# The halves of the probability rows are added on VectorE instead of GpSimd

### Which function is being tuned?

```python
def one_block(args):
    blk, qblk, kblk, vblk = args
    logits = jnp.einsum('bqkgd,bskd->bkgqs', qblk, kblk).astype(jnp.float32) * scale
    valid = in_band & (kj >= BLOCK - blk * BLOCK)
    logits = jnp.where(valid, logits, -jnp.inf)
    m = jnp.maximum(jnp.max(logits, axis=-1, keepdims=True), sink)
    p = jnp.exp(logits - m)
    denom = jnp.sum(p, axis=-1, keepdims=True) + jnp.exp(sink - m)
    probs = (p / denom).astype(vblk.dtype)
    return jnp.einsum('bkgqs,bskd->bqkgd', probs, vblk)
```

### What was edited?

The addition of the two halves moves from GpSimd to VectorE, into `denominators`, in front of the sum that gives the denominator. The semaphore `joined` is raised by VectorE. GpSimd's function `join` and its eight calls go.

```diff
@@ -943,6 +943,8 @@
             def denominators(u):
                 k = u % 2
                 dve.wait_ge(exp_done, u + 1)
+                nc.vector.tensor_add(prob[:, k, :, 0:P], prob[:, k, :, 0:P], prob[:, k, :, P:2 * P])\
+                    .then_inc(joined, 1)
                 nc.vector.tensor_add(denom[:, k, :], rowsum[:, k, :], sinkd[:, k, :]).then_inc(denom_ready, 1)
                 dve.wait_ge(denom_ready, u + 1)
                 nc.vector.reciprocal(rden[:, k, :], denom[:, k, :]).then_inc(rden_ready, 1)
@@ -1162,13 +1164,6 @@
-            def join(u):
-
-                k = u % 2
-                pool.wait_ge(exp_done, u + 1)
-                nc.gpsimd.tensor_tensor(prob[:, k, :, 0:P], prob[:, k, :, 0:P], prob[:, k, :, P:2 * P], ALU.add)\
-                    .then_inc(joined, 1)
-
             def output_left(t):
@@ -1186,8 +1181,6 @@
             value_steps()
-            for u in range(STEPS):
-                join(u)
             for t in range(TT):
                 output_left(t)
```

### What does the profiler show before the change?

The page is one execution under the profiler, slowest core; times in us unless marked ns, Lnnn a source line. Parts: engine busy times, 40 slices in busy tenths (PEclk is TensorE's granted clock), DMA queues, the critical chain, the costliest instruction groups (busy, mean ns, idle before and its releaser), DMA issues.

```text
span 297.1 us, 4352 instructions; the slowest of 8 cores (295.3 to 297.1 us)
## 1 busy us (share of the span) xinstructions
PE 287.8 (97%) x1625; PEld 250.6 (84%) x1625; DVE 240.7 (81%) x408; ACT 168.7 (57%) x294; POOL 20.3 (7%) x30
## 2 busy tenths in 40 slices
PE   5999999999999999999999999999999999999992
PEld 3879988879999999999998988887888888888881
DVE  1587768997999899999999999999998647746625
ACT  3577535546575848475676665854695444443420
POOL 1100040000020201010110101000000000000001
PEclk9999999999999999999999999999999999999999
DMA  6999652464636343334444444354448963363003
GB/s 127 349 316 288 204 174 110 164 261 145 202 120 244 143 141 142 143 142 143 149 151 176 151 176 164 128 183 141 141 159 289 285 258 145 146 218 130 2 0 141
DMA packets 8516, 51.22 MB, mean 172 GB/s; under 512 B 1328, under 2 KB 1456, under 8 KB 2864
## 3 DMA queue, kind: packets, MB, share of 16 engines
q1 hardware_dynamic: 8352, 50.95, 49.5%
q10 hardware_dynamic: 144, 0.00, 0.0%
HBM read 49.90 MB, written 1.05 MB: 171 GB/s over the span
## 4 chain that ended last, share of the span: by engine, by line
PE 86%; DVE 8%; DMA 2%; ACT 2%; issue 1%; DVEq 0%; POOL 0%; POOLq 0%; ACTq 0%
PE ring_ps L364 28%; PE ring_ps L355 23%; PE ring_ps L341 15%; PE side_ps L364 7%; PE ring_ps L441 3%; DVE w_lo L838 3%; PE side_ps L473 3%; PE side_ps L500 3%; DMA gpre_cols<-g_pre 2%; DVE att L835 1%; PE side_ps L483 1%; DVE qu L838 1%; DVE kk L838 1%; PE side_ps L398 1%; PE ring_ps L387 1%
## 5 line engine op out<-in xcount | busy, mean ns | idle before, releaser
L624 ACT ACTIVATE w_hi<-w_raw 128x1024 fp32r<-128x1024 f32 x90 | 93.5, 1054 | 57.6 <-PE ring_ps L364 29.1
L838 DVE TENSOR_TENSOR w_lo<-w_raw,w_hi 128x1024 fp32r<-128x1024 f32 x90 | 112.8, 1268 | 12.9 <-ACT w_hi L624 12.4
L355 PE MATMUL ring_ps<-h_both,w_hi 128*128 128x512 f32 x192 | 69.7, 400 | 0.0
L364 PE MATMUL ring_ps<-w_hi,h_both 128*128 128x512 f32 x176 | 55.8, 392 | 0.0
L355 PE MATMUL ring_ps<-h_both,w_lo 128*128 128x256 f32 x192 | 49.9, 280 | 0.0
L341 PE MATMUL ring_ps<-h_both,w_hi 128*128 128x258 f32 x256 | 46.1, 282 | 0.0
L355 PEld LDWEIGHTS ring_ps<-h_both,w_hi 128*128 128x128 f32 x192 | 35.8, 188 | 6.7
L341 PEld LDWEIGHTS ring_ps<-h_both,w_hi 128*128 128x128 f32 x256 | 39.3, 188 | 0.3
L364 PEld LDWEIGHTS ring_ps<-w_hi,h_both 128*128 128x128 f32 x176 | 33.1, 188 | 6.8
L355 PEld LDWEIGHTS ring_ps<-h_both,w_lo 128*128 128x128 f32 x192 | 36.3, 189 | 1.4
L341 PE MATMUL ring_ps<-h_both,w_lo 128*128 128x258 f32 x128 | 36.1, 282 | 0.0
(11 more groups left out here) (133 smaller groups left out, 410.0 us busy)
## 6 DMA issues: line engine op xcount, KB each, us to landing
w_raw<-weights SPq DMA_DIRECT2D x44, 1024.0 KB, 5.6
x_rows<-x SPq DMA_DIRECT2D x2, 512.0 KB, 7.1
w_raw<-weights SPq DMA_DIRECT2D x2, 512.0 KB, 9.2
out<-zc SPq DMA_DIRECT2D x4, 256.0 KB, 2.0
zc<-x SPq DMA_DIRECT2D x1, 512.0 KB, 12.8
prob<-g_post SPq DMA_DIRECT2D x1, 512.0 KB, 7.4
mask<-masks SPq DMA_DIRECT2D x1, 384.0 KB, 7.8
rope<-tables SPq DMA_DIRECT2D x1, 192.0 KB, 6.4
```

The costliest lines, as they stand in the source:

```text
L355: ins = nc.tensor.matmul(dst, w, moving, start=kt == 0 and n == 0, stop=kt == KT - 1 and n == 1)
L364: ins = nc.tensor.matmul(dst, left[:, kt, cols], w[:, a, :], start=kt == 0 and n == 0, stop=kt == KT - 1 and n == 2)
L624: return nc.scalar.activation(dst, src, ACT.Copy)
L838: return nc.vector.tensor_tensor(dst, a, b, ALU.subtract)
```

### How long did it take before?

| | us |
|---|---|
| median of three runs | 299.76 |
| the profiled execution | 298.79 |
| its span, slowest core | 297.1 |
| spans of the eight cores | 295.3 to 297.1 |
| TensorE's matmuls busy | 287.8 |
| VectorE busy | 240.7 |
| ScalarE busy | 168.7 |
| GpSimd busy | 20.3 |

### Did it help?

Run time stayed within half a per cent, up by 0.29%.

The changed kernel takes 300.24 us (median of 20 runs) against 299.32 us for the kernel before, run beside it: a ratio of 1.0029, 95% interval 1.0015 to 1.0043, or +0.87 us (0.45 to 1.29). (One run of the changed kernel, at 338 us, was disturbed; the ratios here leave such runs out.) Forecast were +0.8 us and 300.6 us.

A forecast was written before the change was run, and what follows sets the result against it. VectorE, full from 101.85 to about 224 us, was taken to delay TensorE at step 7's `values`. Six adds (3.6 us) less six joins' cost (2.8) give 0.8, so 299.76 + 0.8 = 300.6 us; range 299.2 to 302.2.

The forecast's parts named there:

- What bounds, and where VectorE meets TensorE: VectorE works back to back from 101.85 to about 224 us; loss before 201.68 shifts TensorE one for one at step 7's `values`.
- The joins' price: In steps 2 to 7 each GpSimd join lengthens a w_lo, costing VectorE 0.47 us; removing six gives back 2.8 us.
- The sum of 0.8 us: VectorE's new lateness over steps 2 to 7: six adds, 3.6 us, less 2.8 us given back by the joins.
- 0.13 to 0.14 per step: VectorE's new lateness in each of steps 2 to 7, add at 0.60 us against join at 0.47.
- The add's distance of 0.60: In VectorE's full queue, `denom` follows each new add 0.60 us after its start, as with the mask products.
- What TensorE makes of it: Step 7's `values` load moves from 201.74 to 202.54, no stall earlier; L500 waits about 1.1 us, and no other wait.
- the prediction's own signs of being wrong: w_lo still 1.68 us, idle time around the add, L500's wait unchanged, or a new TensorE wait on w_lo or a bank.
- The margin of unit 64: w_lo of unit 64 ends half a us before its matmuls; VectorE and TensorE move together, so it is kept.
- A: Add costs no more than the join's overlap, or lateness is absorbed before step 7's `values`: 0.0 us, 299.8 us; chance 0.18.
- B: VectorE overloaded: join's overlap not given back, adds cost 3.6 us in full at `values`, 303.4 us; chance 0.07.
- C: The add breaks the overlap of neighbouring VectorE instructions, 0.84 us each: 2.2 us more, 302.0 us; chance 0.09.
- D: GpSimd's silence frees something unseen on TensorE's path: faster, though even a VectorE with spare time gives 299.7; chance 0.04.

The follow-up runs named there:

- e4: The changed kernel with a second add of the same size behind the first in each step; 303.96 us, ratio to the kernel before 1.0150.
- e7: The kernel before, with GpSimd adding heads 0 and 1 of each step and VectorE heads 2 and 3; 298.98 us, ratio 0.9993.
- e3: The kernel before with no engine adding the halves, so no join at all; 299.12 us, ratio 0.9992.
- e5: The kernel before, GpSimd's joins delayed to run beside VectorE instructions that read PSUM, ScalarE's normalise two units later; 299.60 us, ratio 1.0010.
- e1: The kernel before with only the joins of steps 0 and 1 moved to VectorE; 299.90 us, ratio 1.0015.
- e8: The kernel before with GpSimd's joins of steps 2 to 7 held back to start with w_lo; 303.16 us, ratio 1.0135.

### Why was the prediction right, and where it was not?

*What bounds, and where VectorE meets TensorE.* Right: VectorE does wait once before step 0's `pt_lo` and never from there to 224 us, and its lateness goes to TensorE one for one. e4 shows this over 3.6 us. What the prediction did not work out is how the margin comes to be spent at step 7. Before, TensorE takes 13.70 us for the four units of a step (158.64 to 172.34) and VectorE 13.87 (157.37 to 171.24), so VectorE falls behind by 0.17 us in each step even before the change; after it a step takes 14.03 us (158.35 to 172.38), and in e7 13.76 (116.32 to 171.35 in four steps). Timelines of before:

```profile
157.37 0.69 DVE L838 TENSOR_TENSOR pt_lo<-side_ps,pt_hi 128x512 fp32r<-128x512 f32 x1
158.64 1.12 PE L473 MATMUL side_ps<-kk,qu 128*128 128x256 f32 x8
...
171.24 0.69 DVE L838 TENSOR_TENSOR pt_lo<-side_ps,pt_hi 128x512 fp32r<-128x512 f32 x1
172.34 1.12 PE L473 MATMUL side_ps<-kk,qu 128*128 128x256 f32 x8
```

*The joins' price.* Right within 0.01 us: 0.47 us in step 2, 0.46 on average of steps 2 to 7. e3 and e5 show that it goes with the meeting and not with the weights. That steps 0 and 1 are worth nothing was right too (e1).

*The sum of 0.8 us.* Right in kind, mis-sized: the term "0.13 to 0.14 per step" measured 0.15. From the `pt_lo` of step 0 to the end of step 7's masked product VectorE takes 100.75 us after (102.24 to 202.99) and 99.83 before (101.85 to 201.68), 0.92 more in six steps. In step 2 alone, from whose rows the prediction took both prices, the loss is the forecast 0.13: from the `pt_lo` of step 0 to that of step 1 it is 14.02 us after and 13.89 before. But the w_lo of that step, 1.69 us, is the longest of the six. The others take 1.67 or 1.68, as in steps 4 and 6 (timeline of before), so 0.46 us and not 0.47 is given back on average.

```profile
141.50 1.67 DVE L838 TENSOR_TENSOR w_lo<-w_raw,w_hi 128x1024 fp32r<-128x1024 f32 x1
...
169.25 1.67 DVE L838 TENSOR_TENSOR w_lo<-w_raw,w_hi 128x1024 fp32r<-128x1024 f32 x1
```

The add's distance of 0.60 holds, and another hundredth lies behind the add, where `denom` takes 0.16 us instead of 0.15: 0.60 - 0.46 + 0.01 = 0.15. The stretch shows 0.91 us and the runs give 0.87.

*What TensorE makes of it.* This step failed in part. The prediction followed `values` alone and expected "a wait of TensorE at L500 of about 1.1 us" "and no other". Of places before step 7 it looked at `values` of step 6 alone and wrote "so no stall comes earlier". Measured were 0.8 us at L500 and new waits at `scores` of steps 6 and 7. Before, step 5's `pt_lo` ended at 171.93 and step 7's `scores` started at 172.34, a margin of 0.41 us. Ahead of this `pt_lo` VectorE works through the adds of steps 2 to 6, five at 0.15 us, which is more than the margin. At `scores` of step 6 the margin was 0.58 (158.06 to 158.64), and four adds with the 0.07 us to the load just exceed it. A wait on a bank that did not wait before was one of the prediction's own signs of being wrong. The wait did not change the sum, because VectorE's lateness is the same whichever wait shows it first. From the start of step 1's `scores` to that of step 7's TensorE took 81.68 us after (91.49 to 173.17) and 81.23 before (91.11 to 172.34): half of the loss, 0.45 us, had come out by then, the rest at 203. With a larger change it matters, as e4 shows, where `scores` of steps 4 to 7 wait 3.7 us in all.

*The margin of unit 64* was kept, as the prediction had it, since VectorE and TensorE moved together; on core 5 of the changed kernel w_lo of unit 64 starts at 218.25 and ends (219.47) half a us before the unit's first matmul.

*The rivals.* A (nothing lost): the interval of the ratio excludes it. B (overload in full, 3.6 us): the join's overlap was given back. C (idle time around the add): there is none, the add stands 1.14 us behind w_lo and 0.60 ahead of `denom`. D (faster): even without any join the stretch is shorter by 0.24 us only, a little more than the 0.1 us that the prediction allowed.

### What carries over to other kernels?

Ask of an instruction on GpSimd not how long it runs but what VectorE runs beside it: the same join cost VectorE nothing, some 0.46 us or 1.1 us. If both engines must work, put GpSimd's part beside VectorE's PSUM reads, or make it short enough to end before the next instruction with two SBUF inputs; halving the work between the engines did this here. And where an engine is full, compare what it takes for one round of the work with what the engine that waits for it takes: that shows how fast a margin shrinks. Follow its lateness to every wait that reads it, not only to the one that already shows in the waits: the sum is the same, but the place is not.

### What did the runs show of the hardware that was not expected?

The loser of the overlap does not lose all of it. Where VectorE loses it is 0.13 us less (0.60 against 0.47 before, 1.23 against 1.10 in e8). Where GpSimd loses it is some 0.15 less: the join of step 1 before starts at 98.69, 1.04 us ahead of the end of w_lo, and takes 2.19 us instead of 1.30; that of e8 overlaps w_lo by 1.12 and takes 0.96 longer. Why is not settled here. And in some cores of some runs TensorE's own stretch is 0.14 us shorter, 199.99 instead of 200.13; this was seen only where nothing holds TensorE up, and its cause was not looked for.
